# Encoder layer on one core: the state-space products regrouped onto four 64x64 tile positions

**Trace summary.** How to read it: one execution, slowest core, us unless ns; L and a number is a source line. 1 busy time by engine, 2 the same in 40 slices (tenths; PEclk the granted TensorE clock), 3 DMA queues, 4 the chain that set the end, 5 groups by cost and what they waited for, 6 DMA issues and landing times.

```text
span 1383.3 us, 23743 instructions
## 1 busy us (share of the span) xinstructions
PE 1368.6 (99%) x9106; PEld 1178.1 (85%) x9106; DVE 960.8 (69%) x1300; ACT 677.1 (49%) x978; POOL 131.5 (10%) x190
## 2 busy tenths in 40 slices
PE   8999999999999999999999999999999999999998
PEld 7887888888888888887888888888888888888886
DVE  7989999999985698567666665555555564545454
ACT  5453555555456765345544444444444443333332
POOL 2851111110000000000222220000000000000001
PEclk9999999999999999999999999999999999999999
DMA  9676766666655686664666666666766666666663
GB/s 325 206 242 218 228 212 195 210 190 203 185 164 169 189 303 196 194 197 124 189 190 184 193 185 187 191 185 189 228 186 190 186 188 195 196 193 190 195 198 122
DMA packets 93554, 273.45 MB, mean 198 GB/s; under 512 B 15682, under 2 KB 26306, under 8 KB 93092
## 3 DMA queue, kind: packets, MB, share of 16 engines
q1 hardware_dynamic: 86388, 265.12, 62.3%
q10 hardware_dynamic: 3824, 3.90, 0.8%
q0 software_dynamic: 3264, 3.35, 0.8%
HBM read 267.01 MB, written 5.31 MB: 197 GB/s over the span
## 4 chain that ended last, share of the span: by engine, by line
PE 90%; DVE 4%; POOL 3%; DMA 1%; issue 1%; SPq 0%; ACT 0%; DVEq 0%; ACTq 0%; POOLq 0%
PE bank L1606 41%; PE bank L1609 21%; PE bank L1621 7%; PE bank L1623 7%; PE bank L1622 7%; POOL sq_t L464 1%; DVE wlo L971 1%; PE bank L1739 1%; PE bank L1717 1%; DMA raw<-wstream 1%; PE bank L1697 1%; POOL base L464 0%; DVE scratch L997 0%; DMA lrow<-lam_dram 0%; PE bank L1640 0%
## 5 line engine op out<-in xcount | busy, mean ns | idle before, releaser
L971 DVE TENSOR_TENSOR wlo<-raw,whi 128x1024 fp32r<-128x1024 f32 x463 | 578.7, 1252 | 190.3 <-ACT whi L560 184.3
L560 ACT ACTIVATE whi<-raw 128x1024 fp32r<-128x1024 f32 x463 | 486.7, 1055 | 234.9 <-PE bank L1623 192.7
L1606 PE MATMUL bank<-act,whi 128*128 128x512 f32 x2304 | 582.2, 394 | 6.0 <-DVE act L975 4.1
L1606 PEld LDWEIGHTS bank<-act,whi 128*128 128x128 f32 x2304 | 413.6, 189 | 84.3 <-DVE act L975 5.2
L1609 PEld LDWEIGHTS bank<-act,wlo 128*128 128x128 f32 x2304 | 314.2, 190 | 24.5 <-DVE wlo L971 2.0
L1609 PE MATMUL bank<-act,wlo 128*128 128x256 f32 x2304 | 321.3, 282 | 1.5 <-DVE wlo L971 1.5
L1621 PE MATMUL bank<-whi,mid 128*128 128x512 f32 x340 | 132.3, 389 | 0.0
L1622 PE MATMUL bank<-wlo,mid 128*128 128x512 f32 x340 | 132.3, 389 | 0.0
L1623 PE MATMUL bank<-whi,mid 128*128 128x512 f32 x340 | 132.3, 389 | 0.0
L1526 DVE TENSOR_TENSOR usum<-bank,usum 128x256 f32<-128x256 f32 x44 | 18.7, 425 | 91.5 <-ACT usum L859 91.5
L859 ACT ACTIVATE usum<-bank 128x256 f32<-128x256 f32 x44 | 16.9, 384 | 126.9 <-PE bank L1609 126.9
(11 more groups left out here) (190 smaller groups left out, 1179.7 us busy)
## 6 DMA issues: line engine op xcount, KB each, us to landing
raw<-wstream SPq DMA_DIRECT2D x463, 512.0 KB, 3.7
bt<-b_rows SPq DMA_DIRECT2D x8, 512.0 KB, 5.8
lrow<-lam_dram POOLq DMA_DIRECT2D x96, 32.0 KB, 4.0
lnrow<-lnrows SPq DMA_DIRECT2D x3, 1024.0 KB, 6.3
xraw<-xT SPq DMA_DIRECT2D x8, 256.0 KB, 5.6
bs<-b_states SPq DMA_DIRECT2D x8, 256.0 KB, 4.7
tb<-lag_dram SPq DMA_DIRECT2D x32, 64.0 KB, 3.1
hp<-xtok SPq DMA_DIRECT2D x4, 512.0 KB, 4.6
```

What stands on the lines that cost most here:

```text
L560: act.activation(whi[:, c % HIS, :], raw[:, c % RING, :], ACT.Copy).then_inc(hi_ready, 1)
L971: dve.tensor_tensor(wlo[:, c % RING, :], raw[:, c % RING, :], whi[:, c % HIS, :].bitcast(F32), ALU.subtract).then_inc(lo_ready, 1)
L1606: pe.matmul(bank[:, :], whi[:, sh, i * P:(i + 1) * P], both, start=start and i == 0, stop=stop and i == kn - 1)
```

**Timings so far.**

- Time, median of 3: 1385.35 us
- Profiled execution: time, span: 1385.07 us, 1383.3 us
- TensorE busy: 1368.6 us (99%)
- Weight loads: 1178.1 us (85%)
- VectorE busy: 960.8 us (69%)
- ScalarE busy: 677.1 us (49%)
- GpSimd busy: 131.5 us (10%)
- `s5_in` products (L1717), busy: 16.6 us, 512 records
- `s5_out` products on the states (L1739): 16.0 us, 1024 records
- `s5_out` products with the lags (L1731): 5.2 us, 256 records
- `blocks` (L1697): 8.6 us, 256 records

**Task.**

```python
def _s5_scan(u, a_re, a_im, log_dt, b_re, b_im, c_re, c_im, reverse):
    lam_bar = jnp.exp(lam * dt)
    b_bar = ((lam_bar - 1.0) / lam)[..., None] * b
    bu = jnp.einsum("blgc,gpc->blgp", u, b_bar)
    _, states = lax.associative_scan(combine, (lam_bar, bu), reverse=reverse, axis=1)
    return einsum("blgp,gcp->blgc", states.real, c_re) - einsum("blgp,gcp->blgc", states.imag, c_im)
...
proj = x @ w_in                       # q, k, v, u, g_att, g_ssm
y_att = neighbourhood_attention(q, k, v, rpb) @ w_na_out
y_s = gelu(y_f + y_b + s5_d * u)      # y_f, y_b: the scan forwards and backwards
y_ssm = (y_s * sigmoid(y_s @ w_glu + b_glu)) @ w_s5_out
mix = (sigmoid(g_att) * y_att + sigmoid(g_ssm) * y_ssm) @ w_out
h = layer_norm(ALPHA * x + mix)
out = layer_norm(ALPHA * h + (silu(h @ w_ffn_gate) * (h @ w_ffn_up)) @ w_ffn_down)
```

**Change tried.**

- Stationary tiles and states: partitions 0 to 63 and 64 to 127 now hold the two directions, where they held the two groups of a pair. The C tile is 16 wide a power instead of 32, with a place for every lag from -3 to 3.
- `s5_in` goes round four 64x64 tile positions, where it held two at a time; `s5_out` makes the four tokens of a block in one 64-column product on the same four positions: 40 products a head, where there were 80. The two directions come out in two banks.
- D is added in `blocks`, onto the lag matrices; ScalarE copies one bank out, VectorE adds the other, and y goes to DRAM and back to u in another order, by six transfers that ScalarE issues.
- The powers of lambda are stored from SyncE, not GpSimd, and half of head 0's rows are loaded from SyncE; lambda to the fourth is taken from the powers too, and rows of lambda to the zeroth are no longer needed. Head 0's B products are one chunk later and its phase table in front of them.
- The softmax takes a minimum of negated scores and leaves one small instruction out. Gelu is in two halves, three chunks apart.

```diff
-ROWS_N = tuple((d, j, j if d else Q - 1 - j) for d in range(2) for j in range(Q) if (j if d else Q - 1 - j) > 0)
+ROWS_N = tuple((d, j, j + 1 if d else Q - j) for d in range(2) for j in range(Q))
...
+        def y_bank(d):
+            return ps[WB][:, T:2 * T] if d else ps[YB][:, 0:T]
...
@@ sync
+                if c == 25:
+                    sp.wait_ge(lam_kept, 2)
+                    for n in range(1, Q + 1):
+                        o = (n - 1) % 2 * GROUPS
+                        for d in range(2):
+                            sp.dma_start(lam_dram[n - 1, :, d, :, :, :].rearrange("f g q n -> f (g q) n"),
+                                         lamT[o:o + GROUPS, (n - 1) // 2, d, :, :].rearrange("p r n -> p (r n)")).then_inc(lam_stored, 16)
+                if c == 28:
+                    sp.wait_ge(lam_stored, 128)
+                    for d, j, n in ROWS_N:
+                        row = lam_dram[n - 1, 0, d, 1:2, :, :].rearrange("o q n -> o (q n)")
+                        sp.dma_start(lrow[64 + j:128:Q, d, :, :, :].rearrange("p q r n -> p (q r n)"),
+                                     row.to_broadcast([GC, 512])).then_inc(lrow_first, 16)
...
@@ gpsimd
-            pool.wait_ge(lam_kept, 2)
-            for n in range(1, Q):
-                o = (n - 1) % 2 * GROUPS
-                for g in range(2):
-                    pool.dma_start(lam_dram[n - 1, :, g, :, :],
-                                   lamT[o:o + GROUPS, (n - 1) // 2, g, :, :].rearrange("p r n -> p (r n)")).then_inc(lam_stored, 16)
-            pool.wait_ge(rows_set, 2)
-            pool.wait_ge(lam_stored, 96)
-            stage_rows(0)
+            pool.wait_ge(lam_stored, 128)
+            stage_rows(0, [0])
...
@@ scalar
+            def store_y(f):
+                act.wait_ge(fin_step, f + 1)
+                for g in range(2):
+                    act.dma_start(y_dram[f, :, GC * g:GC * g + GC, :],
+                                  y4[64 * g:64 * g + 64, f % 2, :, :].rearrange("p q n -> p (q n)")).then_inc(y_stored, 16)
+            def cross_y(f):
+                act.wait_ge(y_done, f + 1)
+                if f >= 2:
+                    act.wait_ge(y_stored, 32 * (f - 1))
+                act.activation(y4[:, f % 2, :, :].rearrange("p q n -> p (q n)"), y_bank(1), ACT.Copy).then_inc(y_cross, 1)
+            def load_y(f):
+                act.wait_ge(y_stored, 32 * f + 32)
+                for q in range(4):
+                    act.dma_start(u[32 * q:32 * q + 32, f, :].rearrange("p (j n) -> p j n", j=Q),
+                                  y_dram[f, :, :, NB * q:NB * q + NB].rearrange("j r n -> r j n")).then_inc(y_loaded, 16)
...
+                        if j == 3:
+                            store_y(f - 1)
...
+                        if j == 7:
+                            load_y(f - 1)
...
+                    if j == 10:
+                        cross_y(f)
...
@@ vector
-                if j in (13, 14):
-                    form_b(0, j - 13)
-                if j == 15:
+                if j == 13:
                     table(0)
+                if j in (14, 15):
+                    form_b(0, j - 14)
...
-                dve.wait_ge(y_done, 2 * f + 2)
-                dve.scalar_tensor_tensor(out=u[:, f, :], in0=u[:, f, :], scalar=col[:, 72 + f:73 + f], in1=ps[YB][:, 0:T],
-                                         op0=ALU.mult, op1=ALU.add).then_inc(fin_step, 1)
+                y = y4[:, f % 2, :, :].rearrange("p q n -> p (q n)")
+                dve.wait_ge(y_cross, f + 1)
+                dve.tensor_tensor(y, y_bank(0), y, ALU.add).then_inc(fin_step, 1)
...
@@ tensor: blocks, s5_in, s5_out
-                for d in range(2):
+                if f == 0:
+                    pe.wait_ge(d_landed, 16)
+                else:
+                    pe.wait_ge(fin_step, f)
...
+                for g in range(2):
                     for r in range(2):
                         for q in range(4):
-                            c = cp[:, f % 2, r, 4 * d + q, 0:Q, :]
-                            mm = pe.matmul(ps[WB][32 * q:32 * q + 32, (0 if d else 96):(128 if d else 224)], bs[:, r, 4 * d + q, :],
-                                           c[:, ::-1, :] if d else c, start=d == 0 and r == 0, stop=d == 1 and r == 1,
-                                           skip_group_check=True)
+                            pe.matmul(ps[WB][32 * q:32 * q + 32, 0:7 * GC], bs[:, r, 4 * g + q, :], cp[:, f % 2, r, 4 * g + q, :, :],
+                                      start=g == 0 and r == 0, stop=False, skip_group_check=True)
+                for q in range(4):
+                    mm = pe.matmul(ps[WB][32 * q:32 * q + 32, 3 * GC:4 * GC], ident[:, 32 * q:32 * q + 32], dmat[:, f, :],
+                                   start=False, stop=True, skip_group_check=True)
...
-                for first in range(2):
-                    for n in range(8):
-                        q, r = n // 2, n % 2
-                        o = r * 4 * NB + q * NB
-                        for d in range(2):
-                            g = slice(64, 128) if first != d else slice(0, 64)
-                            ut = u4[g, f % 2, q, ::-1] if d else u4[g, f % 2, q, :]
-                            mm = pe.matmul(ps[VB + d][g, o:o + NB], wb[g, r, 4 * d + q, :], ut, start=True, stop=True)
+                for n in range(8):
+                    q, r = n // 2, n % 2
+                    o = r * 4 * NB + q * NB
+                    for g, d in ((0, 0), (1, 1), (0, 1), (1, 0)):
+                        h = slice(64 * g, 64 * g + 64)
+                        ut = u4[h, f % 2, q, ::-1] if d else u4[h, f % 2, q, :]
+                        mm = pe.matmul(ps[VB + g][64 * d:64 * d + 64, o:o + NB], wb[h, r, 4 * d + q, :], ut, start=True, stop=True)
...
-                    for j in range(Q):
-                        for q in range(4):
-                            pe.matmul(ps[YB][32 * q:32 * q + 32, j * NB:j * NB + NB], tb[:, q, j, :], u4[:, f % 2, q, :],
-                                      start=j == 0, stop=False, skip_group_check=True)
+                for q in range(4):
+                    for g in range(2):
+                        h = slice(64 * g, 64 * g + 64)
+                        pe.matmul(y_bank(g)[h, q * NB:q * NB + NB], tb[h, q, :, :].rearrange("p j n -> p (j n)"), u4[h, f % 2, q, :],
+                                  start=q == 0, stop=False, skip_group_check=True)
...
-                for j in range(Q):
+                for q in range(4):
                     for r in range(2):
-                        for q in range(4):
-                            s = sb[:, d, r, q * NB:q * NB + NB - 1]
-                            lo = j * NB + (0 if d else 1)
-                            mm = pe.matmul(ps[YB][32 * q:32 * q + 32, lo:lo + NB - 1],
-                                           cp[:, f % 2, r, 4 * d + q, Q - j if d else j + 1, :], s[:, ::-1] if d else s,
-                                           start=False, stop=d == 1 and j == Q - 1 and r == 1, skip_group_check=True)
+                        for g, d in ((0, 0), (1, 1), (0, 1), (1, 0)):
+                            h, o = slice(64 * d, 64 * d + 64), slice(64 * g, 64 * g + 64)
+                            v = sb[h, g, r, q, 0:NB]
+                            c = cp[h, f % 2, r, 4 * g + q, (0 if d else Q - 1):(Q if d else 2 * Q - 1), :]
+                            mm = pe.matmul(y_bank(d)[o, q * NB:q * NB + NB], c.rearrange("p j n -> p (j n)"), v[:, ::-1] if d else v,
+                                           start=q == 0 and r == 0 and g != d, stop=q == 3 and r == 1, skip_group_check=True)
```

More of the change, by code:

```diff
@@ L132, in build @@
         ident = at("ident", [P, P], F32, 72)
-        col = at("col", [P, 80], F32, 72.75)
+        col = at("col", [P, 72], F32, 72.75)
         stats = at("stats", [P, TT, 4, 6], F32, 73.125)
@@ L146, in build @@
         sq_t = at("sq_t", [P, 2, GROUPS * AT], F32, 83)
-        tmp = at("tmp", [P, 2, 640], F32, 127)
+        tmp = at("tmp", [P, 2, 512], F32, 127)
         bs = at("bs", [P, 2, TILES, 32], F32, 132)
         lrow = at("lrow", [P, 2, 4, 2, NS], F32, 134)
-        cp = at("cp", [P, 2, 2, TILES, Q + 1, 32], F32, 138)
+        cp = at("cp", [P, 2, 2, TILES, 2 * Q - 1, GC], F32, 138)
+        y4 = at("y4", [P, 2, 4, NB], F32, 156)
         wb = at("wb", [P, 2, TILES, NS], F32, 158)
         bt = at("bt", [P, 2, TILES, NS], F32, 162)
-        tb = at("tb", [P, 4, Q, 32], F32, 166)
+        tb = at("tb", [P, 4, Q, GC], F32, 166)
+        dmat = at("dmat", [P, KS, GC], F32, 167)
         ef = at("ef", [P, 4, TILES, NB], F32, 168)
[L156 to L160, removed]
+        rr = at("rr", [P, TILES, NB + 1], F32, 176)
+        mt = at("mt", [P, 2, 2, 4 * NB], F32, 178.0625)
+        cm = at("cm", [P, 2, 512], F32, 178.0625)
+        sb = at("sb", [P, 2, 2, 4, NB + 1], F32, 183.0625)
+        lk = at("lk", [P, 2, Q, GROUPS], F32, 187.125)
         lp = at("lp", [P, 2, Q, GROUPS], F32, 104)
```

(164 more changed lines are left out.)

51 lines of the change are left out of this document (21 added, 30 removed).

**Predicted.** TensorE was taken to bound the head stage. From 1385.4 us, 15 us came off for products in eight heads (0.95 + 0.9 us each) and 1.5 us for the first head's stall, giving 1369 us, range 1362 to 1380.

**Outcome.** Run time went down by 1.1%.

The changed kernel took 1370.88 us (median of 4 runs, 1369.75 to 1371.46) beside 1386.55 us (1385.18 to 1387.91) for the kernel before: a ratio of 0.9886, with a 95% interval of 0.9869 to 0.9903, or 15.7 us less. The span of the profiled execution fell from 1383.3 to 1367.9 us.

The account below looks back on a forecast made before the run.

Parts of the forecast that it names:

- That time off TensorE comes off the end: Head stage: TensorE is busy 42.00 of 42.00 us, so work it drops shortens the kernel while VectorE keeps up.
- That the time is the number of records times some 60 ns, divided by the positions at work: State products: each position takes about 60 ns a record; four 64x64 positions cut the input product from 2.01 to 1.05 us.
- The rival: State products: 64-column weight loads hold four positions at 30 ns a record, products gain nothing, 1384 us; same time, chance 0.08.
- The output's size: Output per head: 64 records at 15 ns, 0.95 us, plus lags 0.5 us, makes 1.45 us instead of 2.35.
- The blocks: Lag blocks per head, about 1.0 us: an eighth fewer columns but four small products more, so no change.
- The first head's stall: First head: earlier lambda rows and the table before the products remove TensorE's 1.54 us wait for a low half, gaining 1.5 us.
- The early lambda rows: Before the first head: rows begun earlier, with the table in front of the products, should take away the stall, 1.5 us.
- The fear of a slower kernel: SyncE's lambda-power waits before weight loads delay the stream two landings of about 4 us, products gain nothing: 1391 us; slower, chance 0.04.
- The path of y through DRAM: Each head's y through DRAM and back, with copies and six ScalarE transfers, lies behind slack of several tiles.

**Why the prediction came out right, and which terms were off.**

The main cause: TensorE spends less time in the state layer's products, because the input product keeps four 64x64 tile positions at work where it kept two, and the output keeps four at work, as before, with half as many records. Of the 15.7 us that the kernel gained (1386.55 to 1370.88 us), 14.2 us are TensorE's time in these products, 1.78 us a head in eight heads: the input product went from 2.01 to 1.10 us, the output with its lag part from 2.35 to 1.54, the blocks from 1.01 to 0.95.

- **That time off TensorE comes off the end: right.** In a steady window TensorE was busy for 40.00 of 40.00 us after as for 42.00 of 42.00 before, at full clock, and VectorE covered 37.56 of the 40.00. The head loop, from its first chunk to the first chunk after it, went from 329.5 us (102.07 to 431.55) to 314.5 (101.53 to 416.00).
- **That the time is the number of records times some 60 ns, divided by the positions at work: right, and shown.** The forecast read about 60 ns a record and position from the old products, both with two positions of 64x64 and with four of 128x32. With the input products issued over two positions at a time, the same 64 records took 1.84 us instead of 1.10, and the kernel 1374.74 us. With the output products issued so, 64 records took 1.79 us, nearly the 1.88 us of the old 128 on narrower tiles, and the kernel took 1375.87 us. Half the number of output products was worth almost nothing on two positions; on four, as many as the old 128x32 tiles already had at work, it brought the output's gain. The rival, that weight loads of 64 columns hold the rate at 30 ns a record, falls: on four positions a record took 17 ns (1.10 us / 64). The Trainium skill, TensorEngine Tiling (Array Packing), section Key Properties, says that different tiles can load weights and multiply in parallel; the 1.10 us agree.
- **The output's size: a little off.** The forecast said 1.45 us for output and lags, measured 1.54; for the input 1.05, measured 1.10. Four positions cost about 69 ns a record and position (17 x 4), not 60. The blocks, forecast as unchanged, gave 0.06 us a head. In sum 14.2 us and not 15.
- **The first head's stall: wrong.** The forecast tied TensorE's stall of 1.54 us in the first head's seventh chunk to VectorE's wait of 3.87 us for the lambda rows some 30 us earlier, and counted 1.5 us for its end. The wait went, and the stall stayed at 1.55 us. In the kernel before, VectorE had already made the wait for rows up: at 101.18 us, ahead of the first head, it stood 1.70 us waiting for a high half. The stall comes from VectorE's load inside that head: with the B products of the second head cut to 8 of 64 states, it went and the span was 1.6 us shorter.
- **A gap that the forecast left out.** In both traces of the old kernel TensorE stood 1.72 and 1.91 us in the first head with no reason that the profile names, two records after the output product; none of the five traces of the changed kernel and its variants shows it. It makes good what the stall did not give, and this is luck: the forecast's sum came out near the measured time because a term that it counted (1.5 us) and one that it did not know (1.7 us) are about as large. Two shorter pauses of the same kind lie in the old kernel's outputs of the third and the sixth head, which took 2.83 and 2.63 us in place of 2.35 (2.68 and 2.78 in its second trace); after the change every head's output took 1.54 or 1.55. In sum that is 14.2 + 1.7 + 0.8 = 16.7 us, against 15.4 us of span. Against it stand TensorE's new delays of 0.32 and 0.23 us at low halves in the first two heads, and a start of the first head's input product that is 0.4 us later (100.06 to 100.44 us), though a second execution of the old kernel had 100.42 us as well; about 0.4 us is left without an account. Why the gap and the pauses are there, and why they went, stays open.
- **The early lambda rows: no gain on the old kernel, but needed.** With the stores and all rows put back to GpSimd and the table behind the B products, the changed kernel took 1374.41 us: VectorE waited 8.67 us for rows, and TensorE 2.81 us for a low half. The new layout needs 24 such transfers, the old one 18. The expectation that this part was worth nothing was wrong by 3.5 us. That earlier rows would have brought the old kernel nothing is argued from VectorE's later wait of 1.70 us in its trace; it was not run.
- **The fear of a slower kernel: the hold-up came, and slack took it.** The forecast feared that SyncE's waits for the lambda powers, now in front of weight loads, would hold up the stream of weights (1391 us; with two whole landings of 4 us on 1384 us it would be 1392). They did: ScalarE stood 6.05 us for a chunk of weights right behind the stores (at 79.34 us), and 19.5 us in 16 waits for weights in all, where the old kernel had 5.5 us in 6, and the changed kernel with stores and rows put back to GpSimd 8.2 us in 8. But TensorE was busy for all of the 10.00 us from 70 to 80 us, and none of its own waits ends on a weight load. The path of y through DRAM cost ScalarE one wait of 2.46 us ahead of the second half of gelu, while TensorE went on.

**What to carry over.**

Where small float32 products on parts of the array bound a stage, work out the time from three numbers together: the records, the time of a record on one position, and the positions at work at once. Going from two to four positions nearly halved the time here, halving the records paid only where four positions stayed at work, and issuing the same products grouped by pairs gave most of either gain away again. The order of issue is part of the tiling, so go round all positions. And a stall is tied to an earlier wait only if the waiting engine has not stood idle on something else in between.

**What the runs showed of the hardware that was not expected.**

- The order among tile positions alone moved 64 records from 1.10 to 1.84 us, with the same operands and banks. The Trainium skill, TensorE: Matmul & The Clock Gate, section The mechanism (of its part on packing small matmuls), says that matmuls keep their order at start and end. The trace does not quite agree: in the changed kernel two records of the output start at 166.85 us, 0.04 us ahead of the last two records of the lag part, which stand before them in the program. That a record which waits for its position holds those behind it would explain the loss, but no run here separates this from other causes.
- With the stores of the lambda powers and all row loads put back to it, GpSimd stood 3.45 us between the seventh and the eighth of eight stores in a row, with no reason that the profile names; six stores in a row in the kernel before, and sixteen row loads in a row in the same kernel, went without such a pause.
- TensorE's gap of 1.7 to 1.9 us at one place of one program came in both of its traces and left with the change of its products.
